# Attention on TensorE: the values of two units in one visit, turned values in the score banks

## The chip, the cores and the metric

The kernel runs on one core of a Trainium2 chip. The metric is device time of one execution in microseconds. TensorE (PE) multiplies, ScalarE (ACT) and VectorE (DVE) work on the vectors, SyncE (SP) issues the DMAs, each with its own in-order queue; semaphores tie them together.

## The reference

One encoder layer is applied to two groups, a sample of 1024 tokens and a prompt of 512. The stage that the change touches is the attention of both head groups:

```python
# windowed attention, 8 heads on 2 key/value heads, with a sink
s = q @ k.T * HEAD_DIM ** -0.5          # 128 queries against 3 blocks of 128 keys
s = where(|key - query| <= 128, s, -1e30)
m = maximum(max(s), sink);  p = exp(s - m)
o = (p / (sum(p) + exp(sink - m))) @ v
# neighbourhood attention on a grid 64 wide, 8 heads
s = q @ k.T * scale + bias              # 8 key rows x 16 key columns around the query
o = softmax(where(valid, s, -1e30)) @ v
```

After it come the two norms and the output projection, and an expert layer with 16 experts. All of it is in float32.

## The kernel before

The program has four stages: `project` (queries, keys, values), `attend`, `mix` (norms, output projection, routing) and `experts`. Only `attend` is changed. It works through 24 blocks of 128 queries: 12 window blocks (256 keys at the ends of a group, otherwise 384) and 12 near blocks, in four strips of three blocks (by strip 288, 384, 384, 288 keys in the two blocks of the sample, and 192 or 256 in the prompt's). Two window blocks come first, then window and near blocks by turns, and at the end two near blocks. A block has four units of two heads each, so there are 96 units.

A unit goes through these steps, each on another engine:

- scores (L922, PE): a product of 64 contraction rows for each head, in one of three score banks
- bound (L863, DVE): scores plus mask or bias, into `raw`, with the maximum
- exponentials (L828, ACT): one for each head, into one of four slots of `probs`
- flips (L932, PE): the probabilities are transposed, from row halves of the array, into two banks
- copies of the flips (L814, ACT, first half; L875, DVE, second half) to `flipped`
- values (L963, PE): the values of two heads in column halves of the array, accumulated over the key tiles in the bank `mixed_ps`
- copy of values (L820, ACT), to `o_turn`
- turn (L943, PE): transposed back into `out_ps`, which has two banks of its own
- share (L890, DVE): division by the sum, into `ld_out`; the count `scaled` tells SP

TensorE's order in step u is written out by hand: scores of u, flips of u − 2, turn of u − 4, values of u − 3. ScalarE and VectorE have hand-written orders too.

SP waits after each block until its four units are scaled, then issues the block's store (L146, L150), after a near block the bias table three near blocks ahead (L763), and up to two tiles of near values (L771, `load_values`). A strip has six such tiles of 128 or 96 rows of 2 KB. They lie in a ring of V_SLOTS slots, and slots of a strip come free when its third block is scaled:

```python
done = len(V_TILES) * sum(x.kind == 2 for x in blocks[:bi + 1] if not x.window)
for n in range(values, min(values + 2, V_SLOTS + done, len(V_TILES) * STRIPS)):
    load_values(n)
```

The first values of each near block wait for all tiles of the strip:

```python
if not b.window and pair == 0:
    pe.wait_ge(v_in[b.strip % 2], 16 * len(V_TILES) * (b.strip // 2 + 1))
```

At the end of the stage the finished output of token tile 0 is loaded back (L796), turned on TensorE (L164) and split (L838, L896), and one weight tile is split (L805), so that `mix` can begin at once. Between these steps small products (L905) fill TensorE's gaps.

Of the kernel before, what the change touches and what calls it, by code (L numbers as in the profile page):

```python
# [24 lines left out]
ACT = mybir.ActivationFunctionType  # L25
# [667 lines left out]
def attend(nc, d, keep, shared, lead):  # L693
# [4 lines left out]
    with ctx:  # L698
# [12 lines left out]
        PROBS, STATS, BIASES, V_SLOTS, SCORES = 4, 8, 3, 2 * len(V_TILES), 3  # L711
# [19 lines left out]
        FLIP, WEIGH, OUT, STEPS = 2, 4, 4, N + 4  # L731
# [7 lines left out]
        def flip_from(v, i):  # L739
            tiles = units[v][0].tiles  # L740
            return flip_ps[i][0:units[v][0].tile_keys, 0:2 * tiles * HD].rearrange("p (h c q) -> p h c q", h=2, q=HD)
# [59 lines left out]
        @block.scalar  # L801
        def _(act):
            def split(j):
                act.wait_ge(lead.w_in[j], 16)
                act.activation(lead.w_hi[j], lead.w[:, j, :], ACT.Copy,  # L805
                               scale=shared.gain_out[:, j:j + 1]).then_inc(lead.hi_w, 1)

            for u in range(STEPS):
                if 0 <= u - FLIP < N:
                    v = u - FLIP  # L810
                    act.wait_ge(flipped_ps, 2 * v + 1)
                    if 2 * v >= FLIPS:
                        act.wait_ge(weighed, v - FLIPS // 2 + 1)
                    act.activation(flip_to(v, 0), flip_from(v, 0), ACT.Copy).then_inc(copied[0], 1)  # L814
                v = u - WEIGH + 1
                if 0 <= v < N:
                    act.wait_ge(weighed, v + 1)
                    if v >= 2:
                        act.wait_ge(o_turned, v - 1)
                    act.activation(o_turn[:, v % 2, :], mixed_ps[:, 0:P], ACT.Copy).then_inc(o_copied, 1)  # L820
                if u < N:
                    b, r = units[u][0], u % STATS
                    if u >= PROBS // 2:
                        act.wait_ge(flipped_ps, 2 * (u - PROBS // 2) + 2)
                    pair, n = units[u][1], b.keys + b.window
                    for h in range(2):
                        act.wait_ge(added, 2 * u + h + 1)
                        act.activation(probs[:, (2 * u + h) % PROBS, 0:n],  # L828
                                       raw[:, 2 * pair + h, NEAR_KEYS - b.keys:NEAR_KEYS - b.keys + n],
                                       ACT.Exp, bias=neg_top[:, r, h:h + 1], scale=-1.0,  # L830
                                       accum_out=sums[:, r, h:h + 1]).then_inc(exped, 1)

                if u == N - 1:
                    split(0)
                if u == N + 1:
                    for k in range(2):
                        act.wait_ge(lead.turned, k + 1)
                        act.activation(lead.m_hi[:, :, ROW_HALF[k]], by_block(lead_ps[k]), ACT.Copy).then_inc(lead.hi_m, 1)  # L838
                if u == N + 2:
                    split(1)  # L840

        @block.vector
        def _(dve):
# [5 lines left out]
            for u in range(STEPS):  # L849
                if u < N:  # L850
                    b, pair, bi = units[u]
                    r = u % STATS
                    if not b.window and pair == 0:
                        dve.wait_ge(bias_in[b.number % BIASES], 16 * (b.number // BIASES + 1))
                    for h in range(2):
                        dve.wait_ge(scored, 2 * u + h + 1)
                        if b.window:
                            add = band[:, b.mask_at:b.mask_at + b.keys]
                            above = neg_sink[:, 2 * pair + h:2 * pair + h + 1]
                        else:  # L860
                            add = bias[:, b.number % BIASES, 2 * pair + h, 0:b.keys]
                            above = 3.0e38
                        dve.tensor_tensor_reduce(out=raw[:, 2 * pair + h, NEAR_KEYS - b.keys:NEAR_KEYS],  # L863
                                                 in0=score[(2 * u + h) % SCORES][:, 0:b.keys], in1=add, scale=-1.0, scalar=above,
                                                 op0=ALU.add, op1=ALU.min,
                                                 accum_out=neg_top[:, r, h:h + 1]).then_inc(added, 1)
                if 0 <= u - FLIP < N:
                    v, r = u - FLIP, (u - FLIP) % STATS
                    dve.wait_ge(exped, 2 * v + 2)
                    dve.reciprocal(rden[:, r, :], sums[:, r, :]).then_inc(inverted, 1)  # L870

                    dve.wait_ge(flipped_ps, 2 * v + 2)
                    if 2 * v >= FLIPS:
                        dve.wait_ge(weighed, v - FLIPS // 2 + 1)
                    dve.tensor_copy(flip_to(v, 1), flip_from(v, 1)).then_inc(copied[1], 1)  # L875
                if u >= OUT:
                    v, r = u - OUT, (u - OUT) % STATS
                    b, pair, bi = units[v]
                    dve.wait_ge(o_turned, v + 1)
                    dve.wait_ge(inverted, v + 1)  # L880
                    if pair == 0 and bi >= O_SLOTS:

                        dve.wait_ge(stored[bi % O_SLOTS], 16 * (bi // O_SLOTS))
                    if b.window:
                        dst = o[:, bi % O_SLOTS, :].rearrange("p (h c e) -> p h c e", h=2, c=PAIRS)[:, :, pair, :]
                    else:
                        dst = o[:, bi % O_SLOTS, pair * P:(pair + 1) * P].rearrange("p (h e) -> p h e", h=2)

                    own = out_ps[:, :, 0:HD]
                    dve.tensor_tensor(dst, own,  # L890
                                      rden[:, r, :].unsqueeze(2).broadcast_to([P, 2, HD]),
                                      ALU.mult).then_inc(scaled, 1)
                if u >= N + 2:
                    k = u - (N + 2)
                    dve.wait_ge(lead.hi_m, k + 1)
                    dve.tensor_tensor(lead.m_lo[:, :, ROW_HALF[k]], by_block(lead_ps[k]),  # L896
                                      lead.m_hi[:, :, ROW_HALF[k]].bitcast(F32), ALU.subtract).then_inc(lead.lo_m, 1)

        @block.tensor
        def _(pe):  # L900
            def fill(n):

                both = ident[:].bitcast(BF16)
                for _ in range(n):
                    nc.tensor.matmul(score[2][:, 0:2 * P], both[:, 0:P], both, start=True, stop=True)  # L905

            for u in range(STEPS):
                if u < N:
                    b, pair, bi = units[u]
                    for h in range(2):  # L910
                        if 2 * u + h >= SCORES:
                            pe.wait_ge(added, 2 * u + h - SCORES + 1)
                        rows = slice(h * HD, (h + 1) * HD)
                        if b.window:
                            q = keep.q.at(rows, pair, b.tile * P, P)
                            k = keep.k.at(rows, 0, b.first_key * P, b.keys)
                        else:
                            q0 = b.kind * GROUP + b.strip * P
                            q = keep.q.at(rows, QA + pair, q0, P)
                            k_rows = keep.k.at(rows, KA + pair, b.group + b.k_row * GRID_W, b.rows * GRID_W)  # L920
                            k = k_rows.rearrange("p (r c) -> p r c", c=GRID_W)[:, :, KEY_COL[b.strip]:KEY_COL[b.strip] + b.cols]
                        nc.tensor.matmul(score[(2 * u + h) % SCORES][:, 0:b.keys], q, k, start=True, stop=True).then_inc(scored, 1)  # L922
                if 0 <= u - FLIP < N:
                    v = u - FLIP
                    tiles, span = units[v][0].tiles, units[v][0].tile_keys
                    for i in range(2):
                        if v >= 1:
                            pe.wait_ge(copied[i], v)
                    for h in range(2):
                        pe.wait_ge(exped, 2 * v + h + 1)  # L930
                        for c in range(tiles):
                            turned = [nc.tensor.transpose(  # L932
# [1328 lines left out]
```

## Time and profile before

| | |
|---|---|
| median of 3 runs | 2485.3 us (2481.93 to 2485.79) |
| the profiled execution's own time | 2484.71 us |
| its span | 2482.9 us |
| TensorE busy | 2434.5 us, 98% |
| VectorE busy | 1673.5 us, 67% |
| ScalarE busy | 1456.5 us, 59% |
| attention stage, first to last scores | 315.6 to 494.0 us |
| mean granted clock of TensorE | 0.991 |

In the rows, a line of the timeline gives start, length, engine, line, operation, output <- inputs, shape and count, and in brackets the idle time before it and what ended it. Lengths overlap, since matmuls are pipelined and their ends are modelled: starts are the better measure.

### The profile page before, as it was taken

To read this page: it belongs to the slowest core of one execution; us is meant where nothing else is said; L and a number is where in the kernel's file an instruction comes from. 1 tells how busy PE (TensorE), PEld (TensorE's weight loads), DVE (VectorE), ACT (ScalarE), POOL (GpSimd) and SP (SyncE) were. 2 spreads that over 40 slices of the span, in tenths; PEclk is the share of its full clock that TensorE was granted. 3 is DMA by queue.
4 is the path that set the end of the run, shared out by engine and by line. 5 is a ranking of instruction groups with operands and counts; after the bars stand their busy time and mean duration, and the time that the engine had idled before them with its cause. 6 is when DMAs were issued, how large, how long until landed. Compare 5 with 4: busy or idle time off the path is not lost.

```text
span 2482.9 us, 43086 instructions
## 1 busy us (share of the span) xinstructions
PE 2434.5 (98%) x16395; PEld 2178.7 (88%) x16395; DVE 1673.5 (67%) x2432; ACT 1456.5 (59%) x2050; POOL 163.7 (7%) x172
## 2 busy tenths in 40 slices
PE   9999999999889999999999999999999999999997
PEld 7888877777579989899998989999998989999896
DVE  6355278854776767676666767666676767666677
ACT  4332189977555656556565656555565655656574
POOL 0000000000010101101010100101010110101010
PEclk9999999999989999999999999999999999999998
DMA  7353255354376767767676767767676776767696
GB/s 250 123 177 113 62 163 202 122 186 154 111 286 224 260 224 258 240 241 247 234 248 233 250 234 248 256 230 251 223 259 226 256 244 238 251 230 253 228 325 222
DMA packets 104549, 545.29 MB, mean 220 GB/s; under 512 B 11344, under 2 KB 19920, under 8 KB 54800
## 3 DMA queue, kind: packets, MB, share of 16 engines
q1 hardware_dynamic: 97072, 518.19, 59.6%
q0 software_dynamic: 7392, 25.96, 4.5%
q8 instruction: 54, 0.88, 0.1%
q14 instruction: 31, 0.25, 0.0%
HBM read 503.21 MB, written 40.89 MB: 219 GB/s over the span
## 4 chain that ended last, share of the span: by engine, by line
PE 69%; DVE 1%; DMA 1%; ACT 1%; issue 0%; POOL 0%; SPq 0%; DVEq 0%; ACTq 0%
PE ex_gate_ps L2043 16%; PE ex_up_ps L2043 16%; PE ex_gate_ps L2045 7%; PE ex_up_ps L2045 7%; PE ex_down_ps L2058 2%; PE ex_down_ps L2062 2%; PE ex_down_ps L2059 2%; PE ex_down_ps L2060 2%; PE ex_down_ps L2063 2%; PE ex_up_ps L2058 2%; PE ex_up_ps L2062 2%; PE ex_up_ps L2063 2%; PE ex_up_ps L2060 2%; PE ex_up_ps L2059 2%; DMA fi_x<-acc_scratch 1%; PE ex_turn_ps L2011 0%
## 5 line engine op out<-in xcount | busy, mean ns | idle before, releaser
L1879 DVE TENSOR_TENSOR ex_w_lo<-ex_w,ex_w_hi 128x2048 fp32r<-128x2048 f32 x384 | 879.8, 2292 | 440.5 <-ACT ex_w_hi L1775 437.1
L1775 ACT ACTIVATE ex_w_hi<-ex_w 128x2048 fp32r<-128x2048 f32 x384 | 733.4, 1910 | 208.7 <-PE ex_down_ps L2063 106.8
L2043 PE MATMUL ex_gate_ps<-ex_xt,ex_w_hi 128*128 128x384 f32 x2048 | 591.8, 359 | 0.7 <-DVE ex_xt L1885 0.7
L2043 PE MATMUL ex_up_ps<-ex_xt,ex_w_hi 128*128 128x384 f32 x2048 | 592.1, 359 | 0.0
L2045 PE MATMUL ex_up_ps<-ex_xt,ex_w_lo 128*128 128x192 f32 x2048 | 512.7, 250 | 0.0
L2045 PE MATMUL ex_gate_ps<-ex_xt,ex_w_lo 128*128 128x192 f32 x2048 | 512.7, 250 | 0.0
L2045 PEld LDWEIGHTS ex_gate_ps<-ex_xt,ex_w_lo 128*128 128x128 f32 x2048 | 391.1, 191 | 0.6
L2045 PEld LDWEIGHTS ex_up_ps<-ex_xt,ex_w_lo 128*128 128x128 f32 x2048 | 391.2, 191 | 0.0
L2043 PEld LDWEIGHTS ex_gate_ps<-ex_xt,ex_w_hi 128*128 128x128 f32 x2048 | 384.5, 188 | 1.6 <-issue 1.0
L2043 PEld LDWEIGHTS ex_up_ps<-ex_xt,ex_w_hi 128*128 128x128 f32 x2048 | 384.5, 188 | 0.0
L1797 ACT ACTIVATE ex_up_low<-ex_up_ps 128x384 f32<-128x384 f32 x128 | 62.9, 492 | 207.8 <-PE ex_up_ps L2045 207.8
L1795 ACT ACTIVATE ex_gate_low<-ex_gate_ps 128x384 f32<-128x384 f32 x128 | 63.0, 492 | 206.0 <-PE ex_gate_ps L2045 206.0
L469 DVE TENSOR_TENSOR pj_w_lo<-pj_w,pj_w_hi 128x1024 fp32r<-128x1024 f32 x54 | 66.2, 1225 | 146.9 <-ACT pj_w_hi L393 146.5
L393 ACT ACTIVATE pj_w_hi<-pj_w 128x1024 fp32r<-128x1024 f32 x54 | 57.1, 1057 | 128.4 <-PE pj_out L198 92.2
L1700 POOL DMA_INDIRECT acc_scratch<-ex_y_s,ex_scatter_s x15 | 24.3, 1619 | 1421.4 <-DVE ex_y_p L1939 1421.4
L1906 DVE TENSOR_TENSOR ex_up_sum<-ex_up_ps,ex_up_low 128x384 f32<-128x384 f32 x128 | 71.4, 558 | 50.7 <-ACT ex_up_low L1797 50.7
L828 ACT ACTIVATE at_probs<-at_raw,at_neg_top 128x385 f32<-128x385 f32 (+5 forms) x192 | 105.4, 553 | 0.2
L2058 PE MATMUL ex_down_ps<-ex_w_hi,ex_ht 128*128 128x512 f32 x256 | 101.7, 397 | 0.0
L2062 PE MATMUL ex_down_ps<-ex_w_hi,ex_ht 128*128 128x512 f32 x256 | 100.0, 391 | 0.0
L2059 PE MATMUL ex_down_ps<-ex_w_lo,ex_ht 128*128 128x512 f32 x256 | 100.0, 390 | 0.0
L2060 PE MATMUL ex_down_ps<-ex_w_hi,ex_ht 128*128 128x512 f32 x256 | 99.8, 390 | 0.0
L2063 PE MATMUL ex_down_ps<-ex_w_lo,ex_ht 128*128 128x512 f32 x256 | 99.6, 389 | 0.0
(310 smaller groups left out, 4012.3 us busy)
## 6 DMA issues: line engine op xcount, KB each, us to landing
ex_w<-in_w_experts SPq DMA_DIRECT2D x384, 1024.0 KB, 4.8
pj_w<-in_w_in SPq DMA_DIRECT2D x54, 512.0 KB, 3.7
pj_xr<-in_xt SPq DMA_DIRECT2D x12, 512.0 KB, 6.0
o_scratch<-ld_out SPq DMA_DIRECT2D x24, 256.0 KB, 4.6
at_bias<-in_near_bias SPq DMA_DIRECT2D x4, 1536.0 KB, 8.8
q_p<-in_x SPq DMA_DIRECT2D x12, 512.0 KB, 4.5
acc_scratch<-k_p SPq DMA_DIRECT2D x12, 512.0 KB, 5.4
h_scratch<-q_p SPq DMA_DIRECT2D x12, 512.0 KB, 3.0
```

Of the source, the lines that this page charges most:

```text
L469: dve.tensor_tensor(w_lo[:, i % W_SLOTS, :, :].rearrange("p j c -> p (j c)"), w[:, i % W_SLOTS, :], w_hi[:, i % W_SLOTS, :, :].rearrange(" ...
L828: act.activation(probs[:, (2 * u + h) % PROBS, 0:n], raw[:, 2 * pair + h, NEAR_KEYS - b.keys:NEAR_KEYS - b.keys + n], ACT.Exp, bias=neg_to ...
L1775: act.activation(w_hi[:, c % SLOTS, :], w[:, c % SLOTS, :], ACT.Copy).then_inc(hi_w, 1)
L1879: dve.tensor_tensor(w_lo[:, c % SLOTS, :], w[:, c % SLOTS, :], w_hi[:, c % SLOTS, :].bitcast(F32), ALU.subtract).then_inc(lo_w, 1)
L1906: dve.tensor_tensor(up_sum[:], up_ps[:, :, 0:CAP], up_low[:], ALU.add).then_inc(up_summed, 1)
L2043: nc.tensor.matmul(out[:, b, 0:2 * CAP], w_hi[:, slot, f], xt[:, k, :, :].rearrange("p h c -> p (h c)"), start=k == 0, stop=False)
L2045: last = nc.tensor.matmul(out[:, b, 0:CAP], w_lo[:, slot, f], xt[:, k, 0, :], start=False, stop=k == DT - 1)
L2058: nc.tensor.matmul(out[0], s_hi, hi, start=start, stop=False)
L2059: nc.tensor.matmul(out[0], s_hi, lo, start=False, stop=False)
L2060: done = nc.tensor.matmul(out[0], s_lo, hi, start=False, stop=stop)
L2062: nc.tensor.matmul(out[1], both, hi, start=start, stop=False)
L2063: done = nc.tensor.matmul(out[1], both, lo, start=False, stop=stop)
```

## The change

TensorE's loop now takes two units at a time. In the round of an even number a it issues the scores of a − 1, the turn of a − 7, the scores of a, the turn of a − 6, the flips of a − 3, the values of a − 5 and of a − 4, and the flips of a − 2. The orders of ScalarE and VectorE are rewritten to match. The turned values are written to columns 384 to 447 of the score banks, which no score uses, instead of to two banks of their own; with the banks that this frees there are four score banks instead of three and two for `mixed_ps` instead of one. New waits keep a bank from being written by TensorE while VectorE reads it: a bound waits for the turn six units back, and scores wait for the share eight units back. The ring of `probs` grows from four to six slots, and the ring of near values shrinks from twelve to eleven. The fills between the last steps go, except for the last eight, and the turn of token tile 0 moves from the step after the last scores to the last round but one.

```diff
-        PROBS, STATS, BIASES, V_SLOTS, SCORES = 4, 8, 3, 2 * len(V_TILES), 3
+        PROBS, STATS, BIASES, V_SLOTS, SCORES = 6, 8, 3, 2 * len(V_TILES) - 1, 4
...
-        score = [ps(f"at_score{i}", [P, 512]) for i in range(SCORES)]
-        flip_ps = [ps(f"at_flip{i}", [P, 512]) for i in range(2)]
-        mixed_ps = ps("at_mixed", [P, 512])
-        out_ps = ps("at_out", [P, 2, 512])
-        lead_ps = score[0:2]
+        score_ps = ps("at_score", [P, SCORES, 512])
+        score = [score_ps[:, i, :] for i in range(SCORES)]
+        flip_ps = ps("at_flip", [P, 2, 512])
+        mixed_ps = [ps(f"at_mixed{i}", [P, 512]) for i in range(2)]
+        out_ps = [score_ps[:, 2 * i:2 * i + 2, WINDOW_KEYS:WINDOW_KEYS + HD] for i in range(2)]
+        lead_ps = [flip_ps[:, i, :] for i in range(2)]
+        LAG = 6
...
 # ScalarE
+            for a in range(0, N + 6, 2):
+                if 0 <= a - 3 < N:
+                    copy_flips(a - 3)
+                if 0 <= a - 1 < N:
+                    exponential(a - 1, 0)
+                if 0 <= a - 5 < N:
+                    copy_mixed(a - 5)
+                if 0 <= a - 1 < N:
+                    exponential(a - 1, 1)
+                if 0 <= a - 4 < N:
+                    copy_mixed(a - 4)
+                if 0 <= a - 2 < N:
+                    copy_flips(a - 2)
+                if a < N:
+                    exponential(a, 0)
+                    exponential(a, 1)
...
 # VectorE
+                dve.wait_ge(scored, 2 * u + h + 1)
+                if u >= LAG:
+                    dve.wait_ge(o_turned, u - LAG + 1)
...
+            for a in range(0, N + 8, 2):
+                if 0 <= a - 3 < N:
+                    copy_flips(a - 3)
+                if 0 <= a - 4 < N:
+                    invert(a - 4)
+                if a < N:
+                    bound(a, 0)
+                    bound(a, 1)
+                if 0 <= a - 6 < N:
+                    share(a - 6)
+                if 0 <= a - 2 < N:
+                    copy_flips(a - 2)
+                if 0 <= a - 3 < N:
+                    invert(a - 3)
+                if a + 1 < N:
+                    bound(a + 1, 0)
+                    bound(a + 1, 1)
+                if 0 <= a - 5 < N:
+                    share(a - 5)
...
 # TensorE
+                    if 2 * u + h >= SCORES:
+                        pe.wait_ge(added, 2 * u + h - SCORES + 1)
+                    if u >= LAG + 2:
+                        pe.wait_ge(scaled, u - LAG - 1)
...
+            for a in range(0, N + 8, 2):
+                for u in (a - 1, a):
+                    if 0 <= u < N:
+                        scores(u)
+                    if 0 <= u - LAG < N:
+                        turn_mixed(u - LAG)
+                if 0 <= a - 3 < N:
+                    flips(a - 3)
+                for v in (a - 5, a - 4):
+                    if 0 <= v < N:
+                        weigh(v)
+                if 0 <= a - 2 < N:
+                    flips(a - 2)
+                if a == N + 4:
+                    pe.wait_ge(lead.o_in[0], 16)
+                    turn_rows(nc, lead_ps, lead.o[0], ident, lead.turned)
+            fill(8)
```

The bodies of `copy_flips`, `copy_mixed`, `exponential`, `bound`, `invert`, `share`, `flips`, `turn_mixed` and `weigh` are those of the loops before, with the waits counted for the new order.

## Rows read from the trace of the kernel before

**Rows 1.** Stretches: busy time by engine (instructions), granted clock, DMA share, GB/s; attention.
```profile
315.00:502.00 187.00, 185.48 (x2657) 136.56 (x2657) 160.35 (x676) 168.25 (x581) 0.00 (x0) 1.00 0.51 166
```
**Rows 2.** Timeline of TensorE, one unit of 384 keys and the next's start.
```profile
385.38 0.92 PE L922 MATMUL at_score<-k_s,q_s 64*128 64x384 f32 x4
386.13 0.54 PE L932 MATMUL at_flip<-ident,at_probs 64*128 64x64 f32 x12
386.50 0.23 PE L943 MATMUL at_out<-ident,at_o_turn 64*128 64x64 f32 x2
386.66 0.88 PE L963 MATMUL at_mixed<-at_flipped,v_s 128*64 128x128 f32 x12
387.47 0.92 PE L922 MATMUL at_score<-k_s,q_s 64*128 64x384 f32 x4
```
**Rows 3.** Timeline of TensorE, one unit of 256 keys and the next's start.
```profile
466.55 0.70 PE L922 MATMUL at_score<-k_p,q_p 64*128 64x256 f32 x4
467.09 0.41 PE L932 MATMUL at_flip<-ident,at_probs 64*128 64x64 f32 x8
...
467.49 0.66 PE L963 MATMUL at_mixed<-at_flipped,at_v_near 128*64 128x128 f32 x8
468.08 0.70 PE L922 MATMUL at_score<-k_p,q_p 64*128 64x256 f32 x4
```
**Rows 4.** Timeline of ScalarE, the copy of values in a unit of 384 keys.
```profile
387.58 0.28 ACT L820 ACTIVATE at_o_turn<-at_mixed 128x128 f32<-128x128 f32 x1 [0.24 <-PE at_mixed L963]
```
**Rows 5.** Timeline of ScalarE, two such copies around a unit of 256 keys.
```profile
468.20 0.28 ACT L820 ACTIVATE at_o_turn<-at_mixed 128x128 f32<-128x128 f32 x1
...
469.72 0.28 ACT L820 ACTIVATE at_o_turn<-at_mixed 128x128 f32<-128x128 f32 x1
```
**Rows 6.** Timeline of VectorE, two shares around a unit of 384 keys.
```profile
381.72 0.28 DVE L890 TENSOR_TENSOR ld_out<-at_out,at_rden 128x128 f32<-128x128 f32 x1
...
383.58 0.28 DVE L890 TENSOR_TENSOR ld_out<-at_out,at_rden 128x128 f32<-128x128 f32 x1
```
**Rows 7.** Timeline of TensorE in the opening, flips followed by scores.
```profile
318.21 0.32 PE L932 MATMUL at_flip<-ident,at_probs 64*128 64x64 f32 x2
318.32 0.48 PE L922 MATMUL at_score<-k_s,q_s 64*128 64x256 f32 x1
```
**Rows 8.** Timeline of SP's queue behind the last blocks of the first three strips.
```profile
383.89 0.58 SPq L150 DMA_DIRECT2D o_scratch<-ld_out  x1
...
385.14 1.68 SPq L771 DMA_DIRECT2D at_v_near<-v_scratch  x2
...
428.60 0.61 SPq L150 DMA_DIRECT2D o_scratch<-ld_out  x1
...
475.05 0.61 SPq L150 DMA_DIRECT2D o_scratch<-ld_out  x1
```
**Rows 9.** Timeline of TensorE, the first values of the second strip (unit 36).
```profile
390.83 0.88 PE L963 MATMUL at_mixed<-at_flipped,at_v_near 128*64 128x128 f32 x12
```
**Rows 10.** Stretches behind the last blocks of the strips.
```profile
385.00:391.00 6.00, 6.00 (x92) 4.40 (x87) 5.17 (x22) 5.29 (x18) 0.00 (x0) 1.00 0.78 218
394.00:401.00 7.00, 7.00 (x104) 4.96 (x104) 6.15 (x23) 6.29 (x22) 0.00 (x0) 1.00 0.27 102
428.00:437.00 9.00, 9.00 (x118) 6.03 (x118) 7.55 (x32) 8.07 (x28) 0.00 (x0) 1.00 0.80 273
475.00:482.00 7.00, 7.00 (x106) 5.16 (x106) 6.03 (x29) 6.57 (x25) 0.00 (x0) 1.00 0.57 151
```
**Rows 11.** Timeline of TensorE in the next stage, and the stretch after it.
```profile
522.55 0.71 PE L164 MATMUL mx_ps<-ident,ld_merged 64*128 64x64 f32 x16 [1.61 <-ACT ld_merged L1190]
...
524.00:528.00 4.00, 4.00 (x25) 2.52 (x24) 2.59 (x4) 0.73 (x3) 0.00 (x0) 0.57 0.89 333
```
**Rows 12.** Timeline: the last scores (TensorE), and SP's first issue after the stage.
```profile
493.97 0.59 PE L922 MATMUL at_score<-k_p,q_p 64*128 64x192 f32 x4
...
502.20 0.58 SPq L150 DMA_DIRECT2D o_scratch<-ld_out  x1
```

More of the change, by code:

```diff
@@ L842, in _ @@
+            for k in range(2):
+                act.wait_ge(lead.turned, k + 1)
+                act.activation(lead.m_hi[:, :, ROW_HALF[k]], by_block(lead_ps[k]), ACT.Copy).then_inc(lead.hi_m, 1)
+            split(1)
         @block.vector
@@ L848, in _ @@
             dve.wait_ge(negated, 2)
[L849 to L894, printed above, removed]
@@ new lines, in flips @@
+            def flips(v):
+                tiles, span = units[v][0].tiles, units[v][0].tile_keys
+                for i in range(2):
+                    if v >= 1:
+                        pe.wait_ge(copied[i], v)
+                for h in range(2):
+                    pe.wait_ge(exped, 2 * v + h + 1)
+                    for c in range(tiles):
+                        turned = [nc.tensor.transpose(
+                            flip_ps[0:span, i, (h * tiles + c) * HD:(h * tiles + c + 1) * HD],
+                            probs[ROWS[i], (2 * v + h) % PROBS, c * span:(c + 1) * span], ident[ROWS[i], ROWS[i]])
+                            for i in range(2)]
+                for last in turned:
+                    last.then_inc(flipped_ps, 1)
@@ new lines, in turn_mixed, with weigh @@
+            def turn_mixed(v):
+                pe.wait_ge(o_copied, v + 1)
+                if v + LAG >= N:
+                    pe.wait_ge(added, min(2 * (v + LAG - 1), 2 * N))
+                    pe.wait_ge(scaled, v - 1)
+                turned = [nc.tensor.transpose(out_ps[v % 2][:, h, :], o_turn[ROWS[h], v % 2, :],
+                                              ident[ROWS[h], ROWS[h]]) for h in range(2)]
+                turned[1].then_inc(o_turned, 1)
+            def weigh(v):
+                b, pair, bi = units[v]
+                if not b.window and pair == 0:
+                    pe.wait_ge(v_in[b.strip % 2], 16 * len(V_TILES) * (b.strip // 2 + 1))
+                if v >= 2:
+                    pe.wait_ge(o_copied, v - 1)
+                for h in range(2):
+                    pe.wait_ge(copied[h], v + 1)
+                tiles, span = b.tiles, b.tile_keys
+                for i in range(tiles):
@@ L922, in _ @@
[L922 to L932, printed above, removed]
-                                flip_ps[i][0:span, (h * tiles + c) * HD:(h * tiles + c + 1) * HD],
-                                probs[ROWS[i], (2 * v + h) % PROBS, c * span:(c + 1) * span], ident[ROWS[i], ROWS[i]])
-                                for i in range(2)]
-                    for last in turned:
-                        last.then_inc(flipped_ps, 1)
@@ L967, in _ @@
-                if u == N:
-                    pe.wait_ge(added, 2 * N)
-                if u >= N:
-                    fill(3 if u < STEPS - 1 else 8)
-                if u == N:
+                            values = keep.v.tiles(b.first_key + i, 1)[:, 0, h * HD:(h + 1) * HD]
+                        else:
+                            slot = (len(V_TILES) * b.strip + b.v_tiles[i]) % V_SLOTS
+                            values = v_near[0:span, slot, pair * P + h * HD:pair * P + (h + 1) * HD]
```

153 lines of the change are left out of this document (79 added, 74 removed).

## Prediction

> **What bounds the kernel now.** I read the table of stretches first: in the attention stage TensorE is busy all the time at the full clock (2.4 GHz), with ScalarE and VectorE behind it [rows 1]. "Busy" counts modelled ends, so next comes the timeline of TensorE inside one unit. One unit of 384 keys takes 387.47 − 385.38 = 2.09 us: scores 0.75, flips 0.37, turn 0.16, values 0.81 [rows 2]; one of 256 keys takes 468.08 − 466.55 = 1.53 us: 0.54, 0.24, 0.16, 0.59 [rows 3]. The reader can split these into streaming and a fixed part. 128 keys more cost the scores 0.21, so 384 keys are 0.64 of streaming and 0.11 fixed. Four more value instructions (two pairs) cost 0.22, so six pairs are 0.66 and 0.15 fixed. Six pairs of flips take 0.37, so the turn's one pair is 0.06 and 0.10 of its 0.16 is waiting. The fixed part, 0.10 + 0.15 + 0.11 = 0.36 us a unit, lies where the engine goes from row halves (scores, flips, turn) to column halves (values) and back.
>
> Are the others near? ScalarE starts its next copy of values after 0.24 us of idle [rows 4], so it needs 2.09 − 0.24 = 1.85 us for a unit of 384 keys; in a unit of 256 keys it goes from copy to copy in 1.52 us without idle [rows 5]. VectorE goes from share to share in 1.86 us [rows 6]. TensorE bounds, and by 11% at most.
>
> **The changed round trips.** Two units now take scores, turn, scores, turn, flips, values, values, flips. One pair of changes of shape is left instead of two: 0.10 + 0.15 + 0.05 (behind the drain now stands a flip's load, at most its pace of 0.06, in place of the scores' 0.11) = 0.30. The scores now follow a flip or a turn twice. Their load of 0.11 can start when the last pair of 0.06 begins, so 0.05 shows each time. Together 0.40 in place of 0.72: 0.32 for two units, **0.16 a unit**. Bounds: if no load shows, 0.18. For the other end, the opening has the only place where a score follows a flip: the flip group at 318.21 has 0.06 to stream, the score's record starts at 318.32 and its load needs 0.11 more [rows 7], a gap of 0.16 each time, which leaves 0.05 a unit. That place also mixes with waits, so I take 0.16 and keep 0.05.
>
> The Trainium skill ("TensorE: Matmul & The Clock Gate", Part 3, The mechanism) says a weight load overlaps running matmuls only when they sit in another row group. By that the whole 0.11 would show at each of the two scores, 0.03 x 2 for a pair more per unit, and the saving would be near 0.10 a unit; the flips' pace of 0.06 a pair leaves no room for a load between, so the trace speaks against it here.
>
> Do the others let it happen? I laid the new orders over a pair of 384-key units, 3.86 us long. ScalarE has 3.70 us of work, VectorE 3.72. The tightest edges: the second flips must be copied (ready at 3.99, ScalarE reaches them at 4.04), and VectorE's bound of the odd unit waits for a turn issued only in the next round, which shifts VectorE by 0.2 and leaves its copies 0.6 ahead of the flips that wait for them. Four score banks and six probability slots leave 0.6 to 1.3 elsewhere. So 64 units of 288 or 384 keys (by the code 16 and 48) gain 0.155 each: **−9.9**. The 24 units of 256 keys fall onto ScalarE at 1.52, the 8 of 192 keys likewise: **−0.1**. Instruction counts, copies and stores are the same.
>
> **The slot that goes.** V_SLOTS falls from 12 to 11. Strip s + 1 needs six value tiles and its first value product waits for all six. With 12 slots the sixth was asked for at the end of block 2. With 11 it takes the first slot of strip s, and SP asks for it only after the last block of strip s is scaled, behind that block's store and a bias table. That happens three times. The first: the share of unit 31 ended at 383.58 + 0.28 = 383.86 and SP's store follows at 383.89 [rows 6, 8]; unit 36's values begin at 390.83 [rows 9]. In the new order the room shrinks. From the turn of unit 31, TensorE does turn 0.06, scores 0.69, turn 0.06, flips 0.37, shape 0.25, values 1.32, shape 0.05, flips 0.37, then two scores and turns 1.50, flips 0.37, shape 0.25, values of 35 0.66: 5.9 us until the values of 36. VectorE gets from that turn to the end of the share in 0.25 + 0.96 + 0.28 = 1.5. Room: **4.4 us**. With 256- and 288-key units in the mix the same sum gives 3.9 (share of 55 to values of 60) and 3.7 (79 to 84).
>
> How long does the tile take? From 385 to 391 us 6 x 218 = 1308 KB moved: exactly the store (262 KB) and the bias table (1049 KB). The value tiles that were asked for at 385.14 [rows 8] move only after that, at 102 GB/s with a quarter of the DMA share, 262 KB in 2.6 us [rows 10]. So the tile lands 391.0 − 383.9 + 2.6 = 9.7 us after the share. At the second place the store at 428.60 stands behind the output weights too [rows 8]; the crowd ends at 437, 8.4 later [rows 10], so 11.0. At the third the store is at 475.05, the table is smaller, the crowd ends at 482, and a tile of 96 rows needs 1.9: 8.9. Stalls: 9.7 − 4.4, 11.0 − 3.9, 8.9 − 3.7 = 5.3 + 7.1 + 5.2 = **+17.6**. TensorE's queue is in order: behind the waiting values stand flips, scores and turns, and ScalarE and VectorE run dry after about a unit. Nothing gives the time back, since TensorE stays the bound. Ends for the range: 16 if the room stays as wide as at today's pace (0.3 more each), 21 if the tile waits another 1 us behind the table's slow tail each time.
>
> If the tile could pass the table, it would land 1.2 (issue of store and table) + 0.7 (its own) + 2.6 = 4.5 us after the share, almost without a stall. The Trainium skill ("DMA: Bandwidth & Descriptors", Queues, rings and completion order) says each DMA engine consumes descriptors in ring order; the bytes from 385 to 391 agree.
>
> **The clock.** After 1.61 us without work at 520.9 to 522.55 and only short work after it, the granted clock was 0.57 over the next four microseconds, mostly the level of 1.2 GHz [rows 11]. Three idle stretches of 5 to 7 us should each do that: 4 x 0.43 = 1.7 us lost, **+5.1** in all. Between 0 (the fall and the return both lie in the idle) and 7.
>
> **The end.** From the last scores to the next stage's start pass 502.20 − 493.97 = 8.2 us [rows 12]. Now the turn of the finished first tile is moved behind the last values, and the turns lag by six units, so the store that lets this tile be read back comes some 3 us later against the scores. TensorE then turns it at about 6.3 after the last scores (0.7), ScalarE and VectorE copy its halves (1.1 and 0.7), the last weight split (1.1) follows: about 9.7. **+1.5**, between 0.5 and 2.5.
>
> **Sum**, on the profiled execution's own 2484.7 us (span 2482.9; the median of the runs shown is 2485.3, so 0.6 above): 2484.7 − 10.0 + 17.6 + 5.1 + 1.5 = 2498.9, predicted **2499 us**, 0.5% slower.
>
> **Rivals.**
> (A) Faster: the tile is there in time, because a small tile on a quarter of the DMA engines slips past the table. 2484.7 − 10.0 + 1.5 = 2476.2. It decides from where the tile lands within 5.5 us of the share (stalls under 4 us in all). Against it stand the bytes of rows 10, for it only that values moved a little with the crowd elsewhere.
> (B) The stalls come, the clock stays up: 2493.8.
> (C) The shape changes give back little (0.05 a unit, 3.2 in all), with stalls and clock: 2484.7 − 3.2 + 17.6 + 5.1 + 1.5 = 2505.7.
> (D) The stalls are half as long, since the crowd is thinner (the next block's store is not in it): 2484.7 − 10.0 + 8.8 + 1.7 + 1.5 = 2486.7, no change that can be told.
>
> **From this to the numbers.** Forecast 0.45, A 0.13, B 0.20, C 0.11, D 0.11. Least that the forecast's terms give is 2484.7 − 11.5 + 16 + 0 + 0.5 = 2489.7, most 2484.7 − 3.2 + 21 + 7 + 2.5 = 2512. The range has to leave out A and the extreme of C: 2486 to 2508. A measurement of this kernel tells about 0.2% (5 us) from no change. Faster is A, 0.13; within 0.2% D and a sliver of B, 0.13; slower the rest, 0.74.
>
> **What would show it.** Right: waits of TensorE for a DMA of v_near, three of them, 5 to 7 us, at the first values of each new strip; a granted clock near 0.5 just after each; rounds of two 384-key units in 3.86 us between; stretches of 256 keys at 1.52 a unit with ScalarE never idle. Wrong: no such waits (A, and the time falls to 2476), waits under 3 us (D), or score records that start 0.16 after the flips' stream ends (C). A wait of ScalarE or VectorE growing between rounds would show that the orders don't fit as I laid them.

## The result and the profile after

| | before | after |
|---|---|---|
| median of 6 runs | 2483.85 us (2481.93 to 2485.79) | 2495.61 us (2493.49 to 2498.96) |
| profiled execution, its span | 2484.7, 2482.9 us | 2495.2, 2493.4 us |
| first to last scores of the attention stage | 178.4 us | 190.7 us |
| last scores to the next stage's first issue on SP | 8.2 us | 9.2 us |

The ratio is 1.0048 with a 95% interval from 1.0036 to 1.006: the change makes the kernel slower by half a per cent. 2499 had been predicted, within 2486 to 2508.

The stretch of the stage (columns as in [rows 1], which it answers to) comes first. The kernel after:

```profile
315.00:506.00 191.00, 170.30 (x2546) 137.85 (x2542) 153.94 (x655) 158.59 (x562) 0.00 (x0) 0.93 0.46 149
```

TensorE, busy in practically all of the stage before, now stands idle for about 20 us of it, at a mean clock of 0.93 instead of 1.00. The waits of the stage say for what (engine, output, line, releaser: total us, count, longest; PEld is TensorE's load of weights):

```profile
PEld at_mixed L998 <- DMA at_v_near<-v_scratch: 21.1, 3, 8.3
```

Three waits for a value tile, at the places that the prediction named. They stand in TensorE's timeline, here with the group before the first one and the two behind it:

```profile
384.53 0.88 PE L998 MATMUL at_mixed<-at_flipped,v_s 128*64 128x128 f32 x12
...
391.76 1.55 PE L998 MATMUL at_mixed<-at_flipped,at_v_near 128*64 128x128 f32 x12 [6.35 <-DMA at_v_near<-v_scratch]
...
393.24 0.90 PE L966 MATMUL at_flip<-ident,at_probs 64*128 64x64 f32 x12
393.93 1.42 PE L956 MATMUL at_score<-k_s,q_s 64*128 64x384 f32 x4
...
441.90 1.55 PE L998 MATMUL at_mixed<-at_flipped,at_v_near 128*64 128x128 f32 x12 [8.05 <-DMA at_v_near<-v_scratch]
...
491.66 1.55 PE L998 MATMUL at_mixed<-at_flipped,at_v_near 96*64 96x128 f32 x12 [5.99 <-DMA at_v_near<-v_scratch]
```

In [rows 9] the same values begin without a wait. A second thing is to be read here. The values behind each wait take 1.55 us where the same twelve took 0.88 in [rows 2], and the scores at 393.93 take 1.42 instead of 0.9: the engine came out of its wait at half its clock. The stretches of the kernel after (last three columns: granted clock, DMA share, GB/s) follow the first wait, then take in the opening of the stage, the second wait and the work behind the third:

```profile
386.00:388.00 2.00, 0.00 (x0) 0.00 (x0) 0.69 (x3) 0.48 (x2) 0.00 (x0) 1.00 0.73 256
388.00:390.00 2.00, 0.00 (x0) 0.00 (x0) 0.00 (x0) 0.00 (x0) 0.00 (x0) 0.56 0.29 105
390.00:392.00 2.00, 0.24 (x2) 0.24 (x4) 0.00 (x0) 0.00 (x0) 0.00 (x0) 0.50 0.26 101
392.00:394.00 2.00, 2.00 (x26) 1.67 (x24) 0.00 (x0) 0.28 (x1) 0.00 (x0) 0.50 0.18 69
394.00:396.00 2.00, 2.00 (x16) 1.09 (x14) 1.04 (x3) 1.69 (x5) 0.00 (x0) 0.74 0.00 0
396.00:398.00 2.00, 2.00 (x42) 1.76 (x40) 2.00 (x10) 1.43 (x5) 0.00 (x0) 1.00 0.10 38
...
316.50:320.00 3.50, 3.50 (x23) 3.23 (x23) 2.86 (x13) 2.86 (x13) 0.00 (x0) 0.51 0.97 317
...
436.00:446.00 10.00, 4.10 (x32) 3.05 (x34) 0.69 (x3) 1.96 (x6) 0.00 (x0) 0.50 0.20 72
...
492.00:497.00 5.00, 5.00 (x50) 3.73 (x48) 1.67 (x7) 1.80 (x6) 0.00 (x0) 0.50 0.02 3
```

From 388 to 390 nothing runs on any engine. The clock falls to its level of 1.2 GHz during the idle, stays there past 394, and is full again from 396. The table also shows that the tile moves alone at the end: 101 to 105 GB/s on a DMA share of 0.26 to 0.29, as in [rows 10], and it landed at 391.71. SP's queue, which answers to [rows 8], had issued it right behind the store and the bias table:

```profile
381.06 0.58 SPq L150 DMA_DIRECT2D o_scratch<-ld_out  x1
381.68 0.59 SPq L764 DMA_DIRECT2D at_bias<-in_near_bias  x1
382.31 1.66 SPq L772 DMA_DIRECT2D at_v_near<-v_scratch  x2
...
430.16 0.61 SPq L150 DMA_DIRECT2D o_scratch<-ld_out  x1
...
482.38 0.61 SPq L150 DMA_DIRECT2D o_scratch<-ld_out  x1
```

And where nothing waits? One round of two 384-key units in TensorE's timeline of the kernel after, against the single unit of [rows 2]:

```profile
402.22 0.87 PE L956 MATMUL at_score<-k_s,q_s 64*128 64x384 f32 x4
402.92 0.22 PE L978 MATMUL at_score<-ident,at_o_turn 64*128 64x64 f32 x2
402.98 0.87 PE L956 MATMUL at_score<-k_s,q_s 64*128 64x384 f32 x4
403.68 0.22 PE L978 MATMUL at_score<-ident,at_o_turn 64*128 64x64 f32 x2
403.73 0.54 PE L966 MATMUL at_flip<-ident,at_probs 64*128 64x64 f32 x12
404.20 1.53 PE L998 MATMUL at_mixed<-at_flipped,v_s 128*64 128x128 f32 x24
405.67 0.59 PE L966 MATMUL at_flip<-ident,at_probs 64*128 64x64 f32 x12
406.09 0.86 PE L956 MATMUL at_score<-k_s,q_s 64*128 64x384 f32 x4
```

406.09 − 402.22 = 3.87 us for two units; before it took 4.17. So the pairing works as drawn, and the waits lie at three places alone. Which share of it is due to what, the experiments tell.

### The profile page after: what moved, and what is told of

Its sections match the earlier page's. It is cut to its first block, busy times and chain, and to the rows that moved or that the text cites. A ratio compares the mean times of both kernels' runs of the same rounds, so it can differ in the third digit from the quotient of the medians.

```text
span 2493.4 us, 43415 instructions
## 1 busy us (share of the span) xinstructions
PE 2424.6 (97%) x16386; PEld 2185.0 (88%) x16386; DVE 1672.8 (67%) x2432; ACT 1454.0 (58%) x2050; POOL 163.7 (7%) x172
## 4 chain that ended last, share of the span: by engine, by line
PE 69%; DVE 1%; DMA 1%; ACT 1%; issue 0%; POOL 0%; SPq 0%; DVEq 0%; ACTq 0%
PE ex_gate_ps L2089 16%; PE ex_up_ps L2089 16%; PE ex_gate_ps L2091 7%; PE ex_up_ps L2091 7%; PE ex_down_ps L2104 2%; PE ex_down_ps L2108 2%; PE ex_down_ps L2105 2%; PE ex_down_ps L2106 2%; PE ex_down_ps L2109 2%; PE ex_up_ps L2104 2%; PE ex_up_ps L2108 2%; PE ex_up_ps L2109 2%; PE ex_up_ps L2105 2%; PE ex_up_ps L2106 2%; DMA fi_x<-acc_scratch 1%; PE ex_turn_ps L2057 0%
```

## The experiments

The times are medians of five runs, of eight in experiment 6 and of eleven in experiments 4, 5 and 9; the kernel before ran beside each group of kernels at 2484.05 to 2485.03 us, and the ratios are against it. "In the stage" means from the first scores to the last.

**1. All twelve value slots back.** To give the twelfth value slot room in SBUF, the six probability slots go back to four.

```diff
-PROBS, STATS, BIASES, V_SLOTS, SCORES = 6, 8, 3, 2 * len(V_TILES) - 1, 4
+PROBS, STATS, BIASES, V_SLOTS, SCORES = 4, 8, 3, 2 * len(V_TILES), 4
```

> The change with twelve slots of near values again and four slots of probabilities instead of six (by the order, each exponential already stands behind the flips two units back, so four should be enough). My theory: the loss lies in the three waits for the value tile and the low clock behind them. Then the waits are gone, TensorE stays at 2.4 GHz through the stage, first to last scores take 190.7 - 26.9 = 164 us, and the time is 2495.6 - 27 = 2469 us, 0.6% faster than the kernel before. Rival: the smaller ring of probabilities holds ScalarE up; rounds of two 384-key units go from 3.87 to over 4 us and the time is 2475 or more. Second rival: the loss is in the paired order itself; the time stays at 2490 or above.

Measured: 2468.89 us (2468.51 to 2469.34), ratio 0.9939, interval 0.9926 to 0.9953. The stretch of the stage:

```profile
315.00:480.00 165.00, 163.75 (x2562) 133.78 (x2564) 154.59 (x662) 159.12 (x566) 0.00 (x0) 1.00 0.53 174
```

No wait for a tile, full clock, rounds of 3.86 to 3.88 us, 162.6 us in the stage where the kernel before takes 178.4 and the kernel after 190.7. The missing slot with all that follows it costs the kernel after about 27 us in the stage (28.1 less the 1.2 that belong to the opening, see experiment 6); without it the change is a gain of 15.8 us in the stage. The smaller ring of probabilities plays little part in this: experiment 3 keeps six slots of it and comes within 1.6 us.

**2. The missing slot alone, on the kernel before.**

```diff
-PROBS, STATS, BIASES, V_SLOTS, SCORES = 4, 8, 3, 2 * len(V_TILES), 3
+PROBS, STATS, BIASES, V_SLOTS, SCORES = 4, 8, 3, 2 * len(V_TILES) - 1, 3
```

> The kernel before with eleven slots of near values and nothing else. My theory: the sixth tile lands 10.6, 11.7 and 9.3 us after the share of its strip's last unit, as in the changed kernel, and the old order has 7.0, about 6.3 and 5.6 us of room: three waits of about 3.6, 5.4 and 3.7 us, 12.7 in all, and with the low clock about 4 more: 2484 + 13 to 17 = 2497 to 2501 us. Rival: the wait is a thing of the paired order, whose values come closer behind the share; then the waits are under 1 us each and the time is within 3 us of the kernel before.

Measured: 2503.35 us (2502.41 to 2506.53), ratio 1.0081, interval 1.0067 to 1.0095. Its waits in the stage:

```profile
PE at_mixed L963 <- DMA at_v_near<-v_scratch: 12.9, 3, 4.8
```

The same three waits in the old order, shorter since a round trip of one unit leaves more room between the share and the first values of the next strip. The stage takes 17.8 us more, of which 12.9 to 13.3 are the waits; half the clock was granted at 395.5 to 398.9, 443.3 to 450.1, 497.9 to 501.3 and, in the next stage, 542.3 to 545.7. The mechanism is the slot's, whatever the order; the time lies 2.4 us above the upper end of what was expected.

**3. Eleven slots, but each given back as soon as its block is done.** A near block of kind 0, 1 or 2 is the last reader of one, three or two tiles of its strip. The kernel after counts all six as done behind the third only.

```diff
-done = len(V_TILES) * sum(x.kind == 2 for x in blocks[:bi + 1] if not x.window)
+done = sum((1, 3, 2)[x.kind] for x in blocks[:bi + 1] if not x.window)
```

> The change with eleven slots, but a slot counts as free as soon as its own tile has been used for the last time (tile 0 after the first block of a strip, tiles 1 to 3 after the second, 4 and 5 after the third). My theory: the twelfth tile is asked for two blocks earlier, no wait is left, the time is 2469 us, within 2 us of the kernel with twelve slots. Rival: a ring of eleven is too small in any case, or the earlier loads collide with bias tables; a wait of 3 us or more stays at a strip's start, time 2475 or more.

Measured: 2470.51 us (2468.65 to 2470.99), ratio 0.9944, interval 0.9931 to 0.9958; no wait for a tile, 163.6 us in the stage. The kernel after has enough slots; it asks too late.

**4. The tile ahead of the bias table in SP's queue.** The two statements of `load_bias` stand behind the loop of `load_values`.

```diff
-if not b.window:
-    if b.number + BIASES < len(near_start):
-        load_bias(b.number + BIASES)
 for n in range(values, min(values + 2, V_SLOTS + done, len(V_TILES) * STRIPS)):
     load_values(n)
     values = n + 1
+if not b.window:
+    if b.number + BIASES < len(near_start):
+        load_bias(b.number + BIASES)
```

> The change with SP's value tiles issued ahead of the bias table, behind the same block. My theory (the tile lies in the DMA queues behind the table): it lands about 4.5, 5.5 and 3.5 us after the share, so waits of about 0.2, 2 and 0.5 us are left, the clock falls once or not at all, time 2469 + 3 to 5 = 2472 to 2474 us. Rival (the tile itself is slow, being moved by a quarter of the engines, or late because it is asked for late): it still lands 9 to 11 us after the share and the time stays at 2495.

Measured: 2490.9 us (2486.59 to 2493.25), ratio 1.0025, interval 1.0016 to 1.0034. SP's queue at the first place, in this kernel:

```profile
380.66 0.58 SPq L150 DMA_DIRECT2D o_scratch<-ld_out  x1
381.28 1.15 SPq L772 DMA_DIRECT2D at_v_near<-v_scratch  x2
382.47 0.81 SPq L764 DMA_DIRECT2D at_bias<-in_near_bias  x1
```

Its waits:

```profile
PE at_mixed L998 <- DMA at_v_near<-v_scratch: 15.5, 3, 6.0
```

A miss. The tile is issued ahead of the table and lands at 390.26, 9.6 us behind the store's issue, where it took 10.65 behind the table. The waits shrink by a quarter only. The tile did pass the table, which now lands last, 13.1 us after its issue and not 7.2 as in the kernel after. But the two moved side by side, and slowly (an issue with KB and us to landing; a stretch with DMA share and GB/s last):

```profile
at_bias<-in_near_bias SPq DMA_DIRECT2D x1, 1024.0 KB, 13.1
386.00:389.00 3.00, 0.00 (x0) 0.00 (x0) 0.30 (x3) 0.09 (x2) 0.00 (x0) 1.00 1.04 211
```

All sixteen DMA engines are busy and move 211 GB/s, where they moved 380 with the table in front (388 to 389 in the kernel before, share 1.08). The packets' records say the same: one of 2048 bytes, a row of the tile, took about 0.15 us instead of the 0.085 that it takes when tiles move alone. Why the two slow each other was not tested. What has fallen is that a tile ahead of the table would be there in time.

**5. The tile ahead of the store as well.**

```diff
+for n in range(values, min(values + 2, V_SLOTS + done, len(V_TILES) * STRIPS)):
+    load_values(n)
+    values = n + 1
 lead.store(...)
 load_bias(...)
```

> The change with the value tiles issued ahead of both the store and the bias table of the same block. With the tiles between store and table the first still landed 9.6 us after the share. My theory: the store's packets start slowly and the tile shares its four engines with the store and the table; first in the queue it lands 5 to 7 us after the share, three waits of 1 to 3 us stay, time 2474 to 2483 us. Rival (the tile's lateness is its own: a start of two us and a quarter of the engines that the following table crowds in any order): it lands 8 to 9 us after the share, time 2487 or more. Second rival (only the store was in the way): it lands 4 us after, time 2470.

Measured: 2479.81 us (2476.67 to 2482.91), ratio 0.9985, interval 0.9976 to 0.9994. The queue and the waits of this kernel:

```profile
382.23 1.15 SPq L772 DMA_DIRECT2D at_v_near<-v_scratch  x2
383.42 0.62 SPq L150 DMA_DIRECT2D o_scratch<-ld_out  x1
```

```profile
PE at_mixed L998 <- DMA at_v_near<-v_scratch: 7.1, 3, 2.5
```

The tile lands at 388.69, 6.5 us behind the block's first issue, as expected, and not 10.65. Even first of all, with the store and the table behind it, it needs 6.5; in experiment 3, where one tile stood alone behind a window block's store (issued at 373.72, landed at 377.64), it needed 3.9.

**6. TensorE kept at work during the waits.** The kernel after, with 54 short products of a bf16 tile ahead of each of the three waits. They write into the bank of values that the waiting product overwrites next; its last content has been copied by then.

```diff
+(the wait for the copy of values two units back, until now behind the next one)
+if b.strip and b.kind == 0:
+    fill(54)
 (the wait for the value tiles)
```

Measured: 2490.47 us (2488.77 to 2491.68), ratio 1.0026, interval 1.0016 to 1.0037. The stretches of the first wait (388.00 to 392.00), which answer to those of the kernel after:

```profile
388.00:390.00 2.00, 2.00 (x21) 1.79 (x20) 0.00 (x0) 0.00 (x0) 0.00 (x0) 1.00 0.32 114
390.00:392.00 2.00, 1.56 (x15) 1.16 (x12) 0.00 (x0) 0.00 (x0) 0.00 (x0) 1.00 0.26 100
```

VectorE and ScalarE still stand still up to 392, so the wait is there as before, but the clock stays at 1.00. The three rounds with a wait take 10.55, 11.38 and 9.72 us instead of 11.94, 13.68 and 11.02, and the rounds after the second and the third take 3.87 and 3.46 instead of 4.26 and 4.67. In the stage that is 7.5 us; 1.2 of them come from the opening, which ran at 0.51 from 316.5 to 320 in the profiled execution of the kernel after and not in this one. So the clock behind the three waits costs 6.3 us.

**7. The two values apart, all the rest of the change kept.** On experiment 1: the values of a − 5 and a − 4 no longer follow each other, which restores the two pairs of shape changes per round.

```diff
+weigh(a - 5)
 flips(a - 3)
-for v in (a - 5, a - 4):
-    weigh(v)
+weigh(a - 4)
 flips(a - 2)
```

> The kernel with twelve slots and four slots of probabilities, with the values of the two units apart again: values, flips, values, flips. All buffers and the other engines' orders stay. My theory (the gain is the change of the array's shape, 0.30 us a pair): rounds of two 384-key units go from 3.87 back to 4.17 us, the time from 2468.9 to about 2480. Rival (the gain is in the buffers, four score banks and two banks of values, and in the other engines' orders): rounds stay under 3.95, time under 2472.

Measured: 2494.43 us (2493.38 to 2496.99), ratio 1.0045, interval 1.0032 to 1.0059; 188.0 us in the stage. One round of it in TensorE's timeline:

```profile
396.03 0.86 PE L956 MATMUL at_score<-k_s,q_s 64*128 64x384 f32 x4
396.73 0.22 PE L978 MATMUL at_score<-ident,at_o_turn 64*128 64x64 f32 x2
396.99 1.00 PE L956 MATMUL at_score<-k_s,q_s 64*128 64x384 f32 x4
397.71 0.34 PE L978 MATMUL at_score<-ident,at_o_turn 64*128 64x64 f32 x2
397.98 0.88 PE L998 MATMUL at_mixed<-at_flipped,at_v_near 128*64 128x128 f32 x12
...
400.54 0.86 PE L956 MATMUL at_score<-k_s,q_s 64*128 64x384 f32 x4
```

4.51 us where 4.17 was expected, and 2494.4 us where 2480 was: the direction is right, the size of the effect twice as large in the round. Another 0.20 of the 0.64 is a wait of the second scores (0.26 behind the turn at 396.73, not 0.06), and the values start 0.27 behind the second turn. In this order the other engines hand over later than TensorE asks, and the run measures that too; it can't be read as the price of the shape changes alone. It does refute the rival: the buffers and the other engines' orders, without the pairing, give no gain.

**8. ScalarE's order.** Units of 256 keys turned out faster in experiment 1 than ScalarE's pace of 1.52 in [rows 5] allows. Its copy of flips is followed there by an exponential, no longer by a copy of values. ScalarE's timeline in experiment 1:

```profile
453.59 0.38 ACT L813 ACTIVATE at_flipped<-at_flip 128x256 f32<-128x256 f32 x1
453.87 0.50 ACT L827 ACTIVATE at_probs<-at_raw,at_neg_top 128x256 f32<-128x256 f32 x1
```

The next one starts after 0.28 us. In the kernel before, with a copy of values behind it, it starts after 0.37: the copy of values at 468.20 [rows 5] stands behind this copy of flips:

```profile
467.83 0.37 ACT L814 ACTIVATE at_flipped<-at_flip 128x256 f32<-128x256 f32 x1
```

The edit, on experiment 1, brings one of the two old neighbourhoods per round back:

```diff
+copy_flips(a - 2)
 copy_mixed(a - 4)
-copy_flips(a - 2)
```

> The kernel with twelve slots and four slots of probabilities, with two neighbours of ScalarE's order exchanged: in each round the copy of the second flips stands ahead of the second copy of values, so that a copy of flips is followed by a copy out of PSUM as in the kernel before and not by an exponential. My theory: behind an exponential a copy of 256-key flips gives way after 0.28 us, behind which a copy of values only after 0.36; ScalarE's work in a round grows by 0.08 us, rounds of 384 keys stay at 3.87 (TensorE bounds), rounds of 256 keys grow from 2.9-3.0 by 0.08 at most, time +0 to +2 us: 2469 to 2471. Rival: values copied later hold the turns and with them the bounds up; rounds grow by 0.2 or more and the time is above 2474.

Measured: 2469.35 us (2468.09 to 2470.88), ratio 0.9942, interval 0.9928 to 0.9955; 163.3 us in the stage, 0.7 more than in experiment 1. The time is what the theory gave, but its ground has fallen. A copy of values starts 0.28 us behind a copy of flips in this run too:

```profile
407.24 0.38 ACT L813 ACTIVATE at_flipped<-at_flip 128x256 f32<-128x256 f32 x1
407.52 0.27 ACT L819 ACTIVATE at_o_turn<-at_mixed 128x128 f32<-128x128 f32 x1
```

So the neighbour didn't make the 0.37 of the kernel before. A wait did, too short to be named in the row: TensorE's values begin at 467.49 and last 0.66, to 468.15 [rows 3], and ScalarE's copy of them starts 0.05 later, at 468.20 [rows 5].

**9. The bias table one block later.** If the table is what makes the tile late, it should help to have none beside it.

```diff
-if not b.window:
-    if b.number + BIASES < len(near_start):
-        load_bias(b.number + BIASES)
+past = blocks[bi - 1] if bi else b
+if not past.window:
+    if past.number + BIASES < len(near_start):
+        load_bias(past.number + BIASES)
```

> The changed kernel with the bias table issued one block later, so that behind the last block of a strip stand only the store and the value tiles. With store, tiles, table in that order the tile took 9.6 us, with tiles, store, table 6.5. My theory: the store in front costs about 3 us, and the table crowds the tile's engines even when it is behind it, which costs another 3 to 4; without the table the tile lands 5.5 to 6.5 us after the share, three waits of 1 to 3 us (the second longest, with output weights under way), time 2474 to 2482 us. Rival (a table behind the tile doesn't touch it, only what is ahead does): the tile still lands 9 us or more after the share and the time is 2488 or more.

Measured: 2488.68 us (2486.3 to 2490.53), ratio 1.0014, interval 1.0005 to 1.0023. The queue at the first place, and the waits:

```profile
380.45 0.58 SPq L150 DMA_DIRECT2D o_scratch<-ld_out  x1
381.07 1.15 SPq L772 DMA_DIRECT2D at_v_near<-v_scratch  x2
```

```profile
PE at_mixed L999 <- DMA at_v_near<-v_scratch: 13.8, 3, 7.2
```

A miss again. With no table beside it the first tile still lands at 388.04, 7.6 us after the store's issue, above the 5.5 to 6.5 of the theory and below the 9 of the rival, and the time of 2488.7 lies where the rival had it. The longest wait is at the second place, where the output weights are on their way.

**10. A slot fewer still.**

```diff
-V_SLOTS = 2 * len(V_TILES) - 1
+V_SLOTS = 2 * len(V_TILES) - 2
```

> The changed kernel with ten slots instead of eleven, the suspected cost once more: two tiles of each strip are then asked for only behind the last block of the strip before. My theory: tiles move one after the other at 100 GB/s, so each of the three waits grows by one tile, 2.6, 2.6 and 2.0 us, 7 us in all, and the time to 2495.6 + 7 = 2503 us, up to 2506 if the clock stays low longer. Rival (the wait is set by the table in front, the tiles share it): the waits grow by less than 3 us in all and the time stays under 2500.

Measured: 2501.61 us (2500.51 to 2504.41), ratio 1.0071, interval 1.0057 to 1.0085. Its waits:

```profile
PE at_mixed L998 <- DMA at_v_near<-v_scratch: 27.2, 3, 10.2
```

6.8 us more of waiting than with eleven slots (20.4, the three waits in brackets above), in the same three waits, for a second tile each time: 2.3 us per tile, near the 2.6 that a tile alone takes to move [rows 10]. The time lies just below the 2503 expected. The stage is 5.8 us longer than in the kernel after, 7.0 without the 1.2 of the latter's opening, so each us of these waits is a us of the stage.

## Why the prediction came out as it did

The stage is 12.3 us longer. By its terms:

| term | predicted | measured | by |
|---|---|---|---|
| pairing | −10.0 | −15.8 | experiment 1 against before, in the stage |
| three waits | +17.6 | +20.5 | experiment 6 (183.2) against experiment 1 (162.6) |
| clock behind them | +5.1 | +6.3 | experiment 6, see there |
| clock elsewhere | 0 | +1.2 in the opening, −1.7 in the next stage (3.4 us at half the clock before, from 524.2 to 527.6, none after) | stretches |
| end | +1.5 | +1.0 | 9.2 against 8.2 |
| sum | +14.2 | +11.5 | |

The profiled executions differ by 10.5. The rest is the start of the stage, which came 0.9 us earlier in the kernel after (314.64, not 315.57). The forecast sat 3.4 us above the median: the gain was larger than forecast by 5.8, the waits with their clock by 4.1, and the small terms and the start make up the rest. Two errors partly cancel, so that the number came this close is in part luck.

**The round of two 384-key units.** Each piece of the round at 402.22 is as the prediction composed it: scores and turn 0.76 and 0.75, flips with the first shape change 0.47, two values with the second 1.47, flips with the third 0.42. The scores start 0.06 behind the turn's start (402.92 to 402.98) and 0.42 behind the flips (405.67 to 406.09), so of their load of 0.11 only some 0.05 show. One bound of the sum was mis-added: if no load showed, the pair would cost 0.30 and the gain would be 0.21 a unit, not 0.18, and the least of the terms 2487.8 and not 2489.7. Where the Trainium skill ("TensorE: Matmul & The Clock Gate", Part 3, The mechanism) has a load overlap only with products in another row group, the round would by the prediction's estimate have been near 3.98; 3.86 to 3.88 in the undisturbed rounds of 384 keys speaks against it here. Rival C is out.

**The step that failed: what the pairing gives elsewhere.** The prediction gave the 256- and 192-key units nothing (−0.1), for ScalarE would hold them at 1.52, and reckoned the opening like the rest. The first eight units take 9.6 us in experiment 1, and 12.7 before: −3.1, where four times 0.155 had been in the sum, as the first four have 256 keys. In the middle of the stage a round of two 256-key units takes 2.8 to 3.0 us instead of 3.05 to 3.3, about 0.1 a unit. The rest of the 5.8 lies in the longer units, which behind the opening gained 0.18 a unit on average. The floor of 1.52 was a misreading: ScalarE went "from copy to copy in 1.52 us without idle" because the copy of values waited 0.09 for TensorE (experiment 8), so TensorE set the 1.52, and ScalarE by itself needs about 1.43. In the new kernel it has no idle time in rounds of 256 keys (fourth number from the left after the stretch's length, 4.00 of 4.00):

```profile
421.00:425.00 4.00, 4.00 (x66) 3.42 (x63) 3.94 (x22) 4.00 (x19) 0.00 (x0) 1.00 0.94 369
```

That fits a ScalarE that sets their pace now, near 1.43 a unit, but no run changed its work to show it. What in the new kernel makes the opening faster (four score banks, or the longer lag) was not separated.

**The waits.** Places, number and cause were right: experiments 1, 2, 3 and 10 each move the slot or its release alone (experiment 1 together with the ring of probabilities), and the waits go, come and grow with it. The sizes were 6.6, 8.3 and 6.2 us instead of 5.3, 7.1 and 5.2, for the tile lands 10.65, 11.7 and 9.2 us behind the store's issue (9.7, 11.0 and 8.9 behind the share in the sum), and the room, which is this less TensorE's wait, is 4.3, 3.6 and 3.2 (4.4, 3.9 and 3.7). That the tile moves only after the table held as well: in the kernel after the table's last packet ended before 388.5, and from there the two tiles moved alone. What failed is the step that a tile which passes the table lands 4.5 us after the share. Behind the store's issue the tile landed after 10.65 us (store, table, tile), 9.6 (store, tile, table) and 7.6 (store, tile); so a table ahead of it costs 3.1 us, and a table behind it still 2.0. With the tile first of all it took 6.5, and alone behind a window block's store 3.9 behind its own issue. The Trainium skill ("DMA: Bandwidth & Descriptors", Queues, rings and completion order) has each DMA engine consume the descriptors of its queue in ring order; the traces agree, for tile and table change places in landing when they do in the queue: 391.71 and 388.92 in the kernel after, 390.26 and 395.58 in experiment 4. What the store and the second tile cost the first one was not separated.

**The clock.** Each of the three waits of 6 to 8 us is followed by work at half the clock, as forecast. The price was 6.3 and not 5.1, for after the second and the third wait it stayed down into the next round (0.50 still from 492 to 497, behind a wait that ended at 491.66). The forecast compared three stalls with the one in [rows 11], which was shorter. Rival B (clock stays up) is what experiment 6 made, and that kernel is 5.1 us faster.

**The rivals D and A.** The waits weren't halved (D). The tile was not in time (A); experiments 1 and 3 show what A would have given, and it would have been 7 us better than its 2476.2, mostly by the 5.8 of the pairing that the sum lacked.

## What to carry to other kernels

When a change takes room from a ring of buffers to pay for something else, work out for the slot that goes: who reads it last, when the request for its next content leaves the queue, how long that takes in the traffic of that place, and how much work stands before its first reader. Here a gain of 15.8 us turned into a loss of 11.8 for one slot, and counting finished tiles per block instead of per strip, one line, gave it back (2470.5); with twelve slots and four probability slots the same order runs in 2468.9 us, 0.6% faster than the kernel before. A wait of several us on TensorE costs its length and then some, here 0.3 us more for each us, since the engine comes back at half its clock.

## What had not been expected of the hardware

- Order in the queue bought little for a small transfer beside a large one: a 262 KB tile issued 1.2 us ahead of a 1 MB table instead of behind it landed about 1 us sooner behind the store (9.6, not 10.65 us), for the two together moved at 211 GB/s with all engines busy. It took 3.9 us with neither table nor second tile beside it.
- A row without a named wait can still end one: ScalarE's 0.37 us from one copy to the next held 0.09 of waiting for TensorE. A copy of 128x256 out of PSUM gave way after 0.28 us to an exponential and to another copy alike (experiments 1 and 8).
- The half clock comes and goes from one execution to the next in the same place: the opening, behind 1.52 us of idle TensorE, ran at 0.51 in one profiled execution and at full clock in another with the same instructions there, 1.2 us apart.
